# A hybrid mixer and three feed-forwards: the linear-attention states moved ahead of a weight's low part and the recurrence, the last up slot split a turn earlier, and the mixer's first operations reordered

## What was changed

In the feed-forwards, the last up slot's high and low part are made one turn earlier, right behind those of the last gate slot. In the mixer's head, ScalarE copies lru_x out of PSUM before it splits lru_g; VectorE takes the second half of the tokens before it makes gqk's low part; the loads of the attention bias, the conditioning row and the first modulation weight wait for the recurrent branch's gate products instead of the transposes. Behind it, VectorE sums the linear attention's states before mk0's low part and the recurrence instead of behind them, and a new semaphore `lru_in` orders ScalarE's write into the buffer that `xc` shares behind the last read of it.

```diff
@@ scalar_program, feed_forward
         high(at[f"gate{n}.{turn_ + 1}"])
+        high(at[f"up{n}.{turn_ + 1}"])
         silu(turn_)
         up_low(turn_)
         hidden_high(turn_)
         turn_ = TURNS - 1
-        high(at[f"up{n}.{turn_}"])
         high(at[f"down{n}.{turn_ - 2}"])
@@ scalar_program, mixer
-    high(at["lru_g"])
     act.wait_ge(sig("xpad_ok"), 1)
     copy_out("lru_x", c.xpad[:, :, 3:])
+    high(at["lru_g"])
...
     act.wait_ge(sig("gla_out"), 1)
+    act.wait_ge(sig("lru_in"), 1)
@@ vector_program, feed_forward
         low(at[f"gate{n}.{turn_ + 1}"])
+        low(at[f"up{n}.{turn_ + 1}"])
         up_sum(turn_)
         hidden(turn_)
         hidden_low(turn_)
         turn_ = TURNS - 1
-        low(at[f"up{n}.{turn_}"])
@@ vector_program, mixer
     take(MIX, 0)
+    take(MIX, 1)
     low(at["gqk"])
-    take(MIX, 1)
     low(at["lru_x"])
...
-    low(at["mk0"])
-    ... (the recurrence's operations, as below)
     dve.wait_ge(sig("gla_kv"), 1)
     dve.wait_ge(sig("gla_exp"), 3)
     ... (the states' operations, unchanged)
     made.then_inc(sig("gla_state"), 1)
+    low(at["mk0"])
+    dve.wait_ge(sig("lru_sqrt"), 1)
+    dve.wait_ge(sig("lru_a"), 1)
+    step(dve.scalar_tensor_tensor(c.uu, c.aa, 1.0, c.tt, ALU.add, ALU.mult))
+    step(dve.memset(c.uu[:, :, 0:1], 1.0))
+    dve.tensor_tensor(c.uu, c.uu, c.xc, ALU.mult).then_inc(sig("lru_in"), 1)
+    dve.wait_ge(sig("lru_in"), 1)
+    for b in range(2):
+        made = dve.tensor_tensor_scan(c.hh[:, b, :], c.aa[:, b, :], c.uu[:, b, :], 0.0, ALU.mult, ALU.add)
+    mark(made)
     dve.wait_ge(sig("gelu_sig"), 1)
@@ gpsimd_program
-    pool.wait_ge(sig("turned"), 4)
+    pool.wait_ge(sig("lru_gates"), 1)
     pool.dma_start(c.moba_bias, t["moba_bias"]).then_inc(sig("bias_landed"), 16)
```

## The program it belongs to

```python
def rg_lru_branch(xb, gb, ...):            # recurrent branch, width 256
    xc = conv4(xb) + conv_b
    r, i = sigmoid(xc @ wa + ba), sigmoid(xc @ wx + bx)
    a = exp(-8 * r * softplus(-lam))
    u = sqrt(-expm1(2 * log_a)) * (i * xc)
    h = scan(a, u)                          # h[t] = a[t] * h[t-1] + u[t]
    return h * gelu(gb)

def gla_chunked(q, k, v, g):                # 4 heads, chunks of 64 tokens
    attn = where(causal, q_d @ k_d.T, 0)
    kv = (k * exp(last - cum)).T @ v        # one per chunk
    s_prev = scan(decay, kv)                # the states: S[n] = decay * S[n-1] + kv[n]
    return attn @ v + q_d @ s_prev

def first_block(x, ...):
    h = rms_norm(x)
    lru_x, lru_g, gq, gk, gv, g_lr, g_out, mq, mk, mv = split(h @ w_in)
    x = x + rms_norm(concat([lru, gla, moba]) @ w_out)
    x = x + rms_norm((silu(h @ w_gate) * (h @ w_up)) @ w_down)
# second_block: short-conv mixer, feed-forward, forgetting attention, feed-forward
```

## Where the time went without the edit

| What | Value |
|---|---|
| time, median of 3 runs | 947.96 us (946.98 to 957.7) |
| the profiled execution's own time | 952.75 us |
| span of that profile | 951.5 us |
| TensorE matmul busy | 902.6 us (95%) |
| VectorE busy | 739.4 us (78%) |
| ScalarE busy | 487.6 us (51%) |
| mean granted TensorE clock | 0.986 of full speed |

### Its profile

The page is one execution under the profiler, slowest core; times in us unless marked ns, Lnnn a source line. Parts: engine busy times, 40 slices in busy tenths (PEclk is TensorE's granted clock), DMA queues, the critical chain, the costliest instruction groups (busy, mean ns, idle before and its releaser), DMA issues.

```text
span 951.5 us, 12887 instructions
## 1 busy us (share of the span) xinstructions
PE 902.6 (95%) x5152; PEld 775.7 (82%) x5152; DVE 739.4 (78%) x997; ACT 487.6 (51%) x651; POOL 72.9 (8%) x152
## 2 busy tenths in 40 slices
PE   5899988999999999998999999999999899999996
PEld 4889878888888898878888888788876788888885
DVE  5577766988877789977998977889888788675555
ACT  5686545444544644544444544576465454454451
POOL 5000001000000010001000000030000101000000
PEclk9989998999999999999999999999999999999998
DMA  6635647888885578555888886356553886556421
GB/s 237 253 135 195 247 157 259 318 326 301 323 312 199 221 289 324 208 184 232 329 319 311 321 333 223 133 182 225 206 208 128 314 315 243 193 192 228 177 89 45
DMA packets 33548, 224.44 MB, mean 236 GB/s; under 512 B 4225, under 2 KB 4753, under 8 KB 7505
## 3 DMA queue, kind: packets, MB, share of 16 engines
q1 hardware_dynamic: 22208, 155.33, 43.2%
q0 software_dynamic: 10960, 67.92, 20.0%
q10 hardware_dynamic: 320, 0.37, 0.1%
HBM read 222.54 MB, written 1.06 MB: 235 GB/s over the span
## 4 chain that ended last, share of the span: by engine, by line
PE 77%; DVE 10%; ACT 7%; issue 3%; DMA 2%; POOL 1%; SPq 0%; ACTq 0%; DVEq 0%
PE ps L385 26%; PE ps L415 25%; PE ps L384 11%; PE ps L401 3%; ACT hi L785 3%; DVE lo L1210 3%; DMA landing<-in_weights 2%; PE ps L437 2%; PE ps L387 2%; PE ps L403 2%; PE ps L481 1%; DVE landing L1287 1%; PE ps L472 1%; PE ps L497 1%; PE ps L464 1%
## 5 line engine op out<-in xcount | busy, mean ns | idle before, releaser
L1210 DVE TENSOR_TENSOR lo<-landing,hi 128x2048 fp32r<-128x2048 f32 x136 | 308.7, 2286 | 40.1 <-ACT hi L785 39.9
L385 PE MATMUL ps<-xs_a,hi 128*128 128x512 f32 x816 | 282.8, 396 | 2.5 <-DVE lo L1210 2.5
L785 ACT ACTIVATE hi<-landing 128x2048 fp32r<-128x2048 f32 x136 | 256.7, 1907 | 13.7 <-DMA landing<-in_weights 13.7
L384 PE MATMUL ps<-xs_a,lo 128*128 128x256 f32 x714 | 199.1, 279 | 0.0
L385 PEld LDWEIGHTS ps<-xs_a,hi 128*128 128x128 f32 x816 | 147.6, 188 | 32.4 <-issue 4.2
L384 PEld LDWEIGHTS ps<-xs_a,lo 128*128 128x128 f32 x714 | 134.6, 189 | 4.6
L415 PE MATMUL ps<-hi,xs_b 128*128 128x512 f32 x480 | 135.0, 393 | 2.0 <-DVE work L1403 1.2
L1287 DVE SCALAR_TENSOR_TENSOR landing<-landing,work 128x1024 f32<-128x1024 f32 x112 | 132.4, 1219 | 4.3 <-DMA landing<-in_ada 4.3
L385 PE MATMUL ps<-xs_b,hi 128*128 128x512 f32 x368 | 127.8, 397 | 1.4 <-DVE lo L1210 1.4
L415 PEld LDWEIGHTS ps<-hi,xs_b 128*128 128x128 f32 x480 | 89.8, 189 | 21.6 <-DVE work L1403 1.8
L384 PE MATMUL ps<-xs_b,lo 128*128 128x256 f32 x322 | 89.8, 279 | 0.0
(11 more groups left out here) (264 smaller groups left out, 1234.0 us busy)
## 6 DMA issues: line engine op xcount, KB each, us to landing
landing<-in_weights SPq DMA_DIRECT2D x146, 1024.0 KB, 5.7
landing<-in_ada POOLq DMA_DIRECT2D x56, 1024.0 KB, 5.1
work<-gate_rows POOLq DMA_DIRECT2D x4, 512.0 KB, 4.1
work<-in_ln_g POOLq DMA_DIRECT2D x4, 512.0 KB, 5.0
work<-in_ln_b POOLq DMA_DIRECT2D x4, 512.0 KB, 7.0
x_res<-in_x SPq DMA_DIRECT2D x2, 512.0 KB, 4.7
work<-in_moba_bias POOLq DMA_DIRECT2D x1, 1024.0 KB, 5.1
out<-x_res SPq DMA_DIRECT2D x4, 256.0 KB, 2.1
```

The costliest lines, as they stand in the source:

```text
L384: pe.matmul(out[:, 0:S], lo[:, h, w], xs[:, k, 0, :], start=False, stop=False)
L385: last = pe.matmul(out, hi[:, h, w], xs[:, k, :, :].rearrange("p a n -> p (a n)"), start=(k == 0), stop=(k == KB - 1))
L785: act.activation(c.hi[:, n % NHL, :], c.raw[:, place, :], ACT.Copy).then_inc(sig("w_hi"), 1)
L1210: dve.tensor_tensor(c.lo[:, h, :], c.raw[:, place, :], c.hi[:, h, :].bitcast(F32), ALU.subtract).then_inc(sig("w_lo"), 1)
```

## Measured

About level: a run takes 0.4% less time than it did.

Over 20 executions of each, the kernel after took 947.97 us (median, 943.16 to 950.78) and the kernel before 950.59 us (946.91 to 957.7). The ratio of the times is 0.996, with a 95% interval of 0.9944 to 0.9977: 0.4% less, or 3.8 us. The two medians alone differ by 2.6 us, which lies inside that interval. The kernel before had stood at 947.96 us by its first three executions; twenty of them put it 2.6 us higher.

The account below looks back on a forecast made before the run. TensorE, busy 95% of the span, was taken as the bound, so only its waits could be won: 2.7 + 0.9 + 2.2 + 2 + 3 = 10.8 us, less 2 us, giving 948 - 9 = 939 us, range 935.0 to 945.0 us.

Parts of the forecast that it names:

- the clock: Mixer, stretch around the states' wait: granted clock 0.75; without that wait most of the lost clock returns, 2 us.
- the last up slot's earlier split in the feed-forwards: Feed-forwards: of TensorE's 4.0 us of waits on low parts, 1 us per feed-forward is won, 3 us.
- waits that come back: Deduction of 2 us from the summed gains, as VectorE and ScalarE also carry the softmax attention behind.
- The second tokens ahead of gqk's low part: Mixer's head: removes most of 1.6 us of token waits, but gqk's low part comes later; 0.9 us counted.
- lru_x's copy ahead of lru_g's split: Mixer's head: convolution done before gv's products end, so the gate products' wait of 2.7 us goes.
- The states ahead: Mixer: states done near 58.5 us, before mq0's products end; TensorE's 2.2 us wait goes, mk0's low part in time.
- The feared collision of the moved 1 MB loads with mq0's and mk0's: Mixer: late slots, and the clock dropping elsewhere, give back all gains and some 3 us more, 951 us.

## Afterwards

### Why the prediction was wrong: the edits' gains were added, one had the wrong sign, and the clock gave nothing

The forecast was 939 us out of 948 us, a gain of 9 us, with a range of 935 to 945 us. The change measured 947.97 against 950.59 us, a ratio of 0.996 (0.9944 to 0.9977).

At equal clock (mean spans brought to the same mean granted clock along a line of 0.79 us for each 0.001) the change is worth 4.4 ± 0.4 us, and by the mean spans as they are 4.9 ± 1.1 us: about half of the forecast gain. The plus-minus is a 95% interval.

**The main cause of the measured gain is the last up slot's earlier split in the feed-forwards.** It was credited with 3 us. That edit alone made the span 3.1 ± 0.6 us shorter at equal clock, out of 4.4 us for the whole change. TensorE's waits on low parts in the feed-forwards fell from 4.0 to 1.4 us. What went are the three waits on the last up slot, 0.8, 0.3 and 1.4 us; the 1.4 us that are left are the last gate slot's. So the sum of this step was right, with 2.6 us by the waits, though not as 1 us in each feed-forward. By mean spans without the correction the edit is worth 1.7 ± 1.2 us, as its executions had a lower mean clock (0.9834 against 0.9852).

**The main cause of the shortfall is in the other four steps**: one had the wrong sign, two won time that ran into another wait or was partly one execution's, and the clock gave nothing. Together they were credited with 7.8 us, less 2 us for waits that come back, and gave 1.3 ± 0.6 us.

**The second tokens ahead of gqk's low part: credited with 0.9 us, costs 1.4 ± 0.9 us.** This is the step with the wrong sign. The prediction saw that the low part would be later and counted only TensorE's own use of it. It missed that gv's 1 MB transfer may start only when gqk's low part is made. ScalarE then waited 5.42 us instead of 0.46 us for gv, and as it works in order, its copy of gqk's sums and the softplus came late. The softplus moved from 28.55 to 31.56 us, and the convolution, which stands behind the softplus's results on VectorE, from 35.22 only to 33.55 us. With that one edit undone, the gate products started at 36.31 instead of 37.07 us without a wait, and the kernel took 944.82 us, 1.4 us less at equal clock than with it.

**lru_x's copy ahead of lru_g's split: credited with 2.7 us, worth 0.9 ± 0.6 us with the states in their old place.** The first half of the mechanism was right: with gqk's low part first the whole 2.7 us wait of the gate products went. But with the states in their old place the won time runs into them: the head's edits alone started the gate products at 36.87 us and TensorE waited 2.64 us for the states, whose products started at 62.49 us, where an execution of the kernel with only the feed-forwards' edit had 62.44 us. That kernel was 0.5 ± 0.5 us longer than before at equal clock. The 0.9 us is what is left for the copy and the later loads together, from a kernel with these and the feed-forwards' edit (4.0 us shorter than before) less that edit alone (3.1 us).

**The states ahead: credited with 2.2 us, worth nothing alone and 1 to 1.8 us behind the faster head.** Alone it took 951.92 against 951.64 us. Behind the faster head, undoing it cost 1.8 ± 0.9 us at equal clock, and a wait of 1.9 us came back. The 2.2 us were partly one execution's: with the same mixer and only the feed-forwards' edit, VectorE began the states 1.5 us earlier (59.80 against 61.34 us), as mq0's transfer held ScalarE up for 1.46 instead of 2.83 us, TensorE came 0.7 us later, and no wait was left. Part of the gain returns in any case. The forecast had mk0's low part still in time, and TensorE indeed does not wait for it; but mq1's transfer does. That low part comes at 56.67 us, where it came at 54.83 us in the kernel with only the feed-forwards' edit, so ScalarE and VectorE run late against TensorE, and the wait at the first probabilities' products grows from 0.37 to 1.1 us.

**The clock: credited with 2 us, worth nothing that can be measured.** In the profiled execution it did as forecast: in the stretch from 60 to 70 us the granted clock rose from 0.75 to 1.00, that is from partly 1.2 GHz to 2.4 GHz throughout. But it was at 0.61 between 710 and 720 us instead, where it had been 1.00 before, and the lead over the profile of before shrank from 9.0 to 5.2 us between 605 and 739 us. A second profile of the kernel after shows the same two places, with 1.00 and 0.63. Over 53 executions of before and 32 of after the mean clocks are 0.9852 and 0.9858, each known to 0.001. The one profile of the kernel before showed where the clock fell in one execution and not what the wait costs on average. The Trainium skill, "TensorE: Matmul & The Clock Gate", section "Part 1: The HAM clock gate (the "warmup" mystery)", says that the window in which the clock's monitor looks at TensorE is not reset when a kernel starts, so that the same kernel's count of slow matmuls differs from run to run. The executions here fit that: in its first 20 the kernel after ran at mean clocks from 0.980 to 0.990.

**The sum.** By the runs it is 3.1 + 0.9 + 1.8 - 1.4 = 4.4 us, where the prediction had 3 + 2.7 + 2.2 + 0.9 + 2, less 2 us for waits that come back. The four measured terms are differences along one chain of kernels (before, feed-forwards' edit, head's edits added, states moved, second tokens first), so they must add up to the whole and are no check on each other; the head and the states share 2.7 us, and in another order each would get another part of it. The starting point was low as well: 947.96 us from three executions, 950.59 us from twenty. With the right start the forecast gain of 9 us would have given 941.6 us, still far from 947.97 us.

The feared collision of the moved 1 MB loads with mq0's and mk0's did not show: with the states ahead, TensorE had no wait on either slot's low part. The later loads were not tried by themselves, so their share of the 0.9 us stays open. It also stays open why the states' move alone is not at least a little faster over all executions. The traces show that the wait it removes can be absent without it, and that about 1 us comes back behind it (0.75 us at the probabilities' products and 0.3 us in the first feed-forward); how many executions had the wait is not known.

### What to carry to other kernels

Before a split, a copy or a low part is moved later in an in-order program, ask which transfer waits for it and which engine's queue then stands behind that transfer; here 3 us of delay to one low part went through a load into a softplus two operations away. Waits on one path don't add: follow the new arrival time to the next operation that waits for something else, and credit only what gets past it. Measure differences of half a per cent with each execution's mean clock beside its time, ask whether the edit may have moved the clock itself, and take no gain, from the clock or from a wait behind a transfer, on the word of one profile.

### What the runs showed of the hardware

- The scatter of a kernel's time here is mostly the clock's. Among 20 executions of the kernel after the spans go from 941.9 to 949.5 us, with a standard deviation of 2.0 us; this kernel's own line of 0.7 us for each 0.001 of mean clock leaves 0.6 us.
- The clock fell behind waits of little more than 2 us in some executions and not in others. Behind the states' wait of 2.24 us the granted clock was 0.75 from 60 to 70 us in the profile of before, and behind one of 2.64 us at the same place it was 1.00 with the head's edits alone. Behind a wait of 2.35 us at the gate products they took 3.04 us, with a granted clock of 0.83 from 36 to 46 us; behind a wait of 2.70 us at the same place in the profile of before they took 1.99 us. The stretch of the first:

```profile
36.00:46.00 10.00, 7.71 (x44) 7.20 (x45) 8.71 (x15) 8.47 (x18) 0.00 (x0) 0.83 0.46 166
```

- The same transfer in the same mixer took different times in two executions. mq0's 1 MB load took 6.25 us in the profile of before, from 40.94 us on. In that of the feed-forwards' edit alone it took about 4.9 us, an estimate from the end of the low part that frees its buffer, near 40.4 us, to the start of mq0's split at 45.36 us.
